# Expert weights in three buffers in place of two, with the first experts' weights requested during the memory attention

**Profiler page.** The page is one execution under the profiler, slowest core; times in us unless marked ns, Lnnn a source line. Parts: engine busy times, 40 slices in busy tenths (PEclk is TensorE's granted clock), DMA queues, the critical chain, the costliest instruction groups (busy, mean ns, idle before and its releaser), DMA issues.

```text
span 3069.2 us, 29146 instructions
## 1 busy us (share of the span) xinstructions
PE 2770.4 (90%) x10153; PEld 1295.4 (42%) x10153; DVE 1201.5 (39%) x2315; ACT 630.3 (21%) x1315; POOL 199.6 (7%) x190
## 2 busy tenths in 40 slices
PE   7899997979999999998999889999896999999993
PEld 5333444434444445555555444444454322222321
DVE  4776524534340001555555531231345333323323
ACT  1211012014340001433344330001320111111110
POOL 3232100310000000000000000000000000000002
PEclk9999998989999999999999999999896999999997
DMA  5100201121130001000000005222036799988887
GB/s 140 60 0 28 83 0 42 62 67 31 31 125 0 21 24 42 21 21 22 21 28 28 1 28 226 84 79 71 1 105 239 273 348 364 345 341 342 345 336 301
DMA packets 153027, 362.45 MB, mean 118 GB/s; under 512 B 10900, under 2 KB 58368, under 8 KB 152928
## 3 DMA queue, kind: packets, MB, share of 16 engines
q1 hardware_dynamic: 134720, 315.54, 28.0%
q0 software_dynamic: 10016, 33.11, 3.3%
q10 hardware_dynamic: 8192, 12.59, 1.1%
HBM read 316.64 MB, written 44.56 MB: 118 GB/s over the span
## 4 chain that ended last, share of the span: by engine, by line
PE 58%; DVE 14%; DMA 11%; issue 9%; ACT 4%; DVEq 2%; POOL 1%; POOLq 1%; SPq 0%; ACTq 0%
PE psum L180 41%; DMA slots<-in_w_gate_up_dram 10%; PE psum L1348 4%; PE psum L1343 3%; DVE ho_mx L1811 3%; ACT e L1639 2%; PE psum L1384 2%; DVEq L1810 2%; DVE wmix L1811 1%; PE psum L881 1%; PE psum L1379 1%; DVE wmix L2246 1%; PE psum L1008 1%; PE psum L835 1%; POOLq L692 1%
## 5 line engine op out<-in xcount | busy, mean ns | idle before, releaser
L180 PE MATMUL psum<-regA,ring 128*128 128x512 f32 x1536 | 678.4, 601 | 10.8 <-issue 5.9
L180 PE MATMUL psum<-ring,regA 128*128 128x384 f32 (+1 forms) x1280 | 463.3, 519 | 3.2 <-DVE regC L1811 1.4
L180 PEld LDWEIGHTS psum<-regA,ring 128*128 128x128 f32 x1536 | 293.1, 193 | 383.4 <-issue 380.5
L180 PEld LDWEIGHTS psum<-ring,regA 128*128 128x128 f32 x1280 | 245.0, 195 | 197.5 <-issue 74.9
L1348 PE MATMUL psum<-slots,xgT 128*64 128x512 f32 x1024 | 226.8, 595 | 0.0
L180 PE MATMUL psum<-regB,ring 128*128 128x512 f32 x512 | 221.5, 592 | 0.6 <-issue 0.6
L1343 PE MATMUL psum<-slots,xgT 128*32 128x512 f32 x1024 | 158.1, 774 | 51.4 <-DMA slots<-in_w_gate_up_dram 50.3
L180 PEld LDWEIGHTS psum<-regB,ring 128*128 128x128 f32 x512 | 97.1, 190 | 123.7 <-issue 123.7
L1348 PEld LDWEIGHTS psum<-slots,xgT 128*64 128x64 f32 x1024 | 70.7, 137 | 157.4 <-issue 157.4
L1384 PE MATMUL psum<-slots,aT 128*64 128x512 f32 x512 | 116.9, 598 | 0.0
L1639 ACT ACTIVATE e<-psum,ho_nm 128x256 f32<-128x256 f32 (+7 forms) x128 | 93.6, 736 | 105.0 <-DVE ho_nm L1811 100.5
(11 more groups left out here) (488 smaller groups left out, 2921.3 us busy)
## 6 DMA issues: line engine op xcount, KB each, us to landing
slots<-in_w_gate_up_dram SPq DMA_DIRECT2D x32, 4096.0 KB, 19.2
slots<-in_w_down_dram SPq DMA_DIRECT2D x32, 2048.0 KB, 9.3
ring<-in_w_in_dram SPq DMA_DIRECT2D x40, 512.0 KB, 5.8
ring<-in_w_in_dram SPq DMA_DIRECT2D x8, 2048.0 KB
x_scratch<-xr SPq DMA_DIRECT2D x24, 512.0 KB, 2.6
y_scratch<-zeros POOLq DMA_DIRECT2D x1, 10752.0 KB, 46.4
ring<-in_w_out_dram SPq DMA_DIRECT2D x4, 2048.0 KB
xr<-x_scratch SPq DMA_DIRECT2D x16, 512.0 KB, 3.9
```

Of the source, the lines that this page charges most:

```text
L180: last = nc.tensor.matmul(o, l, r, start=(n == 0), stop=(n == len(terms) - 1))
```

**Starting point.**

- median of three runs: 3070.48 us
- the profiled execution's own time: 3071.16 us
- its span: 3069.2 us
- TensorE (PE) busy: 2770.4 us, 90%
- VectorE (DVE) busy: 1201.5 us, 39%
- HBM traffic over the span: 118 GB/s
- page, DMA issues: gate and up weights: x32, 4096.0 KB each, 19.2 us to landing
- page, DMA issues: down weights: x32, 2048.0 KB each, 9.3 us to landing
- page, DMA issues: rows in from x scratch: x16, 512.0 KB each, 3.9 us to landing
- chain of waits: DMA of gate and up weights: 10% of the span

**Computes.**

```python
x = x + memory_cross_attention_2(x, mem, norm_cx, norm_mem, w_cq, w_ckv, cq_norm, ck_norm, w_co)
x = x + hierarchical_moe(rms_norm(x, norm_ffn), w_group, b_group, w_router, b_router, w_gate_up, w_down)
...
def expert_block(args):                     # one block of rows that chose expert e
    xb, e = args                            # xb: rows of width 1024
    gu = xb @ w_gate_up[e]                  # (1024, 1024): 4096 KB
    return (jax.nn.silu(gu[:, :512]) * gu[:, 512:]) @ w_down[e]   # (512, 1024): 2048 KB
```

**Patch.** The weights take three buffers in turn. Buffer 0 is where it was; buffer 2 is the old second one; buffer 1 is new: its gate and up weights lie where the memory attention's queries and output product were (B0), its down weights where the memory's values were. The output rows `ys` and the indices `gidx` move out of B0, and the residual rows `xf` of the end move into buffer 2. Expert 0 is requested before the wait for the end of the memory attention, ScalarE requests the down weights and the first half of gate and up of expert 1 as soon as the attention's last product is made, SyncE requests expert 2 after the router, and the second half of expert 1's gate and up once the first rows are gathered. From expert 3 on a request waits for up(e-3) and down(e-3).

```diff
-        ys = [pe_(f"ys{n}", [P, D]) for n in range(2)]
-        gidx = [pe_(f"gidx{n}", [P, 8], I32) for n in range(2)]
-        xf = [at(f"xf{n}", [P, D], S0 + 4096 * n) for n in range(NT)]
+        w_gu = [slots6[:, n, 0:2]....rearrange("p (k n) -> p k n", n=D) for n in range(2)]
+        w_dn = [slots6[:, n, 2].rearrange("p (k n) -> p k n", n=D) for n in range(2)]
+        w_gu.insert(1, at("w_gu1", [P, KT, D], B0))
+        w_dn.insert(1, at("w_dn1", [P, 4, D], S0 + 16384))
+        gidx = [at(f"gidx{n}", [P, 8], S0 + 14336 + 32 * n, I32) for n in range(2)]
+        ys = [at(f"ys{n}", [P, D], S0 + 32768 + 4096 * n) for n in range(2)]
+        xf = [at(f"xf{n}", [P, D], RING + 49152 + 4096 * n) for n in range(NT)]
...
+            def expert_load(e, buf):            # SyncE
+                r_gu, r_dn = ...
+                if not isinstance(e, int) or e >= 3:
+                    sp.wait_ge(S("up_done"), e - 2)
+                sp.dma_start(w_gu[buf], gu_rows[bass.ds(r_gu, D), :]...).then_inc(S(FULL[buf][0]), 16)
+                if not isinstance(e, int) or e >= 3:
+                    sp.wait_ge(S("down_done"), e - 2)
+                sp.dma_start(w_dn[buf], dn_rows[bass.ds(r_dn, FF), :]...).then_inc(S(FULL[buf][1]), 16)
+
+            slot_wait(sp, 0)
+            slot_wait(sp, 1)
+            slot_wait(sp, 2)
+            expert_load(0, 0)
+
             sp.wait_ge(S("co_taken"), 8)
...
-            slot_wait(sp, 0)
-            slot_wait(sp, 1)
-            slot_wait(sp, 2)
-            expert_load(0, 0, False)
             slot_wait(sp, 3)
             sp.wait_ge(once("router_done"), nth("router_done", 1))
-            expert_load(1, 1, False)
-            with sp.Fori(1, EXPERTS // 2) as i:
-                for par in range(2):
-                    expert_load(sp.snap(i * 2 + par), par, True)
+            expert_load(2, 2)
+            for par in range(2):
+                sp.wait_ge(S(f"xg_full{par}"), 16)
+            sp.dma_start(w_gu[1][:, 4:8], gu_rows[D + HALF:2 * D, :]...).then_inc(S("w_full20"), 16)
+            with sp.Fori(1, EXPERTS // 3) as i:
+                for buf in range(3):
+                    expert_load(sp.snap(i * 3 + buf), buf)
+            expert_load(EXPERTS - 2, 0)
+            expert_load(EXPERTS - 1, 1)
+
+            sp.wait_ge(S("up_done"), EXPERTS - 2)
             for t in range(NT):
                 sp.dma_start(xf[t], x3_dram[t * P:(t + 1) * P, :])...
...
-            with pe.Fori(0, EXPERTS // 2 - 1) as i:      # TensorE
-                for m in range(2):
-                    e, par = pe.snap(i * 2 + (1 + m)), 1 - m
-                    up(e, par)
+            with pe.Fori(0, (EXPERTS - 2) // 6) as i:
+                for m in range(6):
+                    e, par = pe.snap(i * 6 + (1 + m)), (1 + m) % 2
+                    up(e, par, (1 + m) % 3, i * 2 + (1 + m) // 3)
                     ...
-                    down(e - 1, 1 - par)
+                    down(e - 1, m % 3, i * 2 + m // 3)
                     turn_product(e)
...
+            act.wait_ge(S("co_ready"), 2 * MH)           # ScalarE, after the memory attention
+            act.dma_start(w_dn[1], ...[FF:2 * FF, :]...).then_inc(S("w_full22"), 16)
+            act.dma_start(w_gu[1][:, 0:4], ...[D:D + HALF, :]...).then_inc(S("w_full20"), 16)
```

More of the change, by code:

```diff
@@ L186, in program @@
         GOES_ON = {"side_done": ("bx_ready", ST), "side_copied": ("bx_taken", ST), "side_tanh": ("scanned", ST),
-                   "side_summed": ("xs_ready", 2), "edge_done": ("xs_taken", 2), "edge_copied": ("glu_ready", 2)}
+                   "side_summed": ("xs_ready", 2), "edge_done": ("xs_taken", 2), "edge_copied": ("glu_ready", 2),
+                   "w_full20": ("xin_full2", 32), "w_full22": ("xin_full3", 32)}
         def base_of(name):
@@ L398, in program, with count_full @@
         assert pe_.pos[0] <= K0
-        pe_ = area(B0)
-        ys = [pe_(f"ys{n}", [P, D]) for n in range(2)]
-        gidx = [pe_(f"gidx{n}", [P, 8], I32) for n in range(2)]
-        xf = [at(f"xf{n}", [P, D], S0 + 4096 * n) for n in range(NT)]
+        w_gu = [slots6[:, n, 0:2].rearrange("p c n -> p (c n)").rearrange("p (k n) -> p k n", n=D) for n in range(2)]
+        w_dn = [slots6[:, n, 2].rearrange("p (k n) -> p k n", n=D) for n in range(2)]
[3 more added lines that the diff above has]
+        ys = [at(f"ys{n}", [P, D], S0 + 32768 + 4096 * n) for n in range(2)]
+        assert pr.pos[0] <= S0 + 14336 and S0 + 32768 + 8192 <= TOP
+        FULL = [("w_full00", "w_full02"), ("w_full20", "w_full22"), ("w_full10", "w_full12")]
+        def count_full(buf, c, third):
+            base = base_of(FULL[buf][c]) if buf == 1 else 0
+            return third * 16 + (16 + base + (16 if buf == 1 and c == 0 else 0))
+        xf = [at(f"xf{n}", [P, D], RING + 49152 + 4096 * n) for n in range(NT)]
         yg = [[at(f"yg{m}{n}", [P, D], RING + 4096 * (4 * m + n)) for n in range(4)] for m in range(2)]
@@ L548, in _ @@
             loads[3] += 1
+            gu_rows = I["w_gate_up_2"][0].rearrange("e k n -> (e k) n")
+            dn_rows = I["w_down_2"][0].rearrange("e k n -> (e k) n")
+            def expert_load(e, buf):
+                r_gu, r_dn = (e * D, e * FF) if isinstance(e, int) else (sp.snap(e * D), sp.snap(e * FF))
+                if not isinstance(e, int) or e >= 3:
+                    sp.wait_ge(S("up_done"), sp.snap(e - 2) if not isinstance(e, int) else e - 2)
+                sp.dma_start(w_gu[buf], gu_rows[bass.ds(r_gu, D), :].rearrange("(k p) n -> p k n", p=P)
+                             ).then_inc(S(FULL[buf][0]), 16)
+                if not isinstance(e, int) or e >= 3:
+                    sp.wait_ge(S("down_done"), sp.snap(e - 2) if not isinstance(e, int) else e - 2)
+                sp.dma_start(w_dn[buf], dn_rows[bass.ds(r_dn, FF), :].rearrange("(k p) n -> p k n", p=P)
+                             ).then_inc(S(FULL[buf][1]), 16)
+            slot_wait(sp, 0)
+            slot_wait(sp, 1)
+            slot_wait(sp, 2)
+            expert_load(0, 0)
             sp.wait_ge(S("co_taken"), 8)
@@ L570, in _ @@
                                  ).then_inc(S(f"h3_stored{(t - 1) % 2}"), 16)
[L572 to L587, removed]
@@ L589, in _ @@
-            slot_wait(sp, 0)
-            slot_wait(sp, 1)
-            slot_wait(sp, 2)
-            expert_load(0, 0, False)
             slot_wait(sp, 3)
             sp.wait_ge(once("router_done"), nth("router_done", 1))
-            expert_load(1, 1, False)
-            with sp.Fori(1, EXPERTS // 2) as i:
-                for par in range(2):
-                    expert_load(sp.snap(i * 2 + par), par, True)
-            sp.wait_ge(once("over_ready"), nth("over_ready", 1))
+            expert_load(2, 2)
@@ new lines, in _ @@
+            for par in range(2):
+                sp.wait_ge(S(f"xg_full{par}"), 16)
+            sp.dma_start(w_gu[1][:, 4:8], gu_rows[D + HALF:2 * D, :].rearrange("(k p) n -> p k n", p=P)
+                         ).then_inc(S("w_full20"), 16)
+            with sp.Fori(1, EXPERTS // 3) as i:
[4 more added lines that the diff above has]
+            sp.wait_ge(S("up_done"), EXPERTS - 2)
@@ L601, in _ @@
             for t in range(NT):
                 sp.dma_start(xf[t], x3_dram[t * P:(t + 1) * P, :]).then_inc(S(f"rows_full{t % 2}"), 16)
+            sp.wait_ge(once("over_ready"), nth("over_ready", 1))
             sp.wait_ge(once("over_ready"), nth("over_ready", 1))
@@ L611, in _ @@
                     sp.wait_ge(S("down_done"), before)
[L612 to L617, removed]
+                    sp.dma_start(w_gu[0], gu_rows[bass.ds(r_gu, D), :].rearrange("(k p) n -> p k n", p=P)
+                                 ).then_inc(S("o_w_full"), 16)
+                    sp.dma_start(w_dn[0], dn_rows[bass.ds(r_dn, FF), :].rearrange("(k p) n -> p k n", p=P)
+                                 ).then_inc(S("o_w_full"), 16)
                     sp.wait_ge(S("y_taken"), made + 1)
@@ L1327, in _, with w_of, up @@
             last.then_inc(once("table_made"), 1)
[L1330 to L1337, removed]
+            def w_of(buf, c):
+                return w_dn[buf] if c == 2 else w_gu[buf][:, :, c * FF:(c + 1) * FF]
+            def up(e, par, buf, third):
                 pe.wait_ge(S("xgt_ready"), e + 1)
-                pe.wait_ge(S(f"w_full{par}0"), n16)
+                pe.wait_ge(S(FULL[buf][0]), count_full(buf, 0, third))
                 for k in range(4):
@@ L1343, in up @@
                         last = nc.tensor.matmul(pair[par][32 * q:32 * q + 32, HALF:], xgT[par][:, kk, WIDE:CAP],
-                                                w_of(par, c)[:, kk], start=(k == 0), stop=(k == 3))
+                                                w_of(buf, c)[:, kk], start=(k == 0), stop=(k == 3))
                 last.then_inc(S("side_done"), 1)
@@ L1348, in up @@
                         last = nc.tensor.matmul(pair[par][WIDE * c:WIDE * c + WIDE, 0:HALF], xgT[par][:, k, 0:WIDE],
```

(34 more changed lines are left out.)

**Effect.** Run time went down by 2.5%.

The changed kernel takes 2993.62 us, the median of four runs (2992.03 to 2995.18); the kernel before, run beside it, takes 3069.67 us. The ratio is 0.9751, with a 95% interval of 0.9735 to 0.9768. The profiled execution has a span of 2992.8 us, where that of before was 3069.2 us: 76.4 us less.

A forecast was written before the change was run, and what follows sets the result against it. Where the change acts, weight delivery was taken to bound the kernel, only because of when weights are requested. 3070.5 - 84 (30 cycles) + 4 (row tiles) = 2990 us, between 2980 and 3010 us.

The forecast's parts named there:

- weights were the limit only because they were requested late: Expert loop: every second expert waits for gate and up weights requested 20.5 us before; a third buffer removes TensorE's waits.
- the slow restarts: First products after a wait for weights: 6.41 us where 3.57 us is normal; to go with the waits.
- A cycle of 17.5 us, a saving of 84 us: Expert loop, 30 experts: each falls from 20.3 to 17.5 us, a little above both limits, 84 us less.
- The two limits: Expert loop: TensorE's unstalled cycle and the delivery of 7.08 MB at 410 GB/s both take 17.3 us.
- About 4 us of cost at the row tiles: First row tiles: expert 1's 4 MB share the engines with a row transfer of 3.9 us, costing about 4 us.
- The early request of expert 0: Before the expert loop: gains nothing of its own, as expert 0's weights weren't waited for.
- The tail: Behind the last down product: stays as it was.
- The way to the other side: Expert loop: gathers and outputs wait behind weights, still 20.3 us an expert, 3075 us in all; chance of slower 0.03.

**Why the prediction was right, with one term too small.**

The main cause, as measured: with a third weight buffer the gate and up weights are requested 34 us before TensorE wants them, where it had been 17 us for every second expert while their transfer took 20.5 us, so TensorE hardly waits any more. From the second expert's first product to the last one's the time fell from 608.6 to 523.5 us, 85.1 us less. With two buffers in turn, as before, and only the early requests kept, that stretch took 608.3 us and the kernel 3078.3 us beside 3067.1 us for the kernel before; with three buffers and no early requests it took 523.8 us. The forecast was 2990 us, the measurement 2993.6 us.

- That weights were the limit only because they were requested late: right. The waits for them fell from 50.3 us to 3.6 us, though the bytes are the same.
- That the slow restarts go too: right. The first products of an expert took 5.3 to 6.6 us after a wait and 3.57 us otherwise; their sum over 30 experts fell from 147.0 to 109.2 us, and the granted clock in the middle of the experts went from 0.91 to 1.00. The Trainium skill, "TensorE: Matmul & The Clock Gate", states in its Part 1 that the throttled clock is the default state and that activity releases it. The trace agrees: behind a wait of 3.5 us in the kernel before the granted clock was 0.50, the lower level of 1.2 GHz, and while TensorE stayed busy it was 1.00, 2.4 GHz.
- A cycle of 17.5 us, a saving of 84 us: 17.45 us and 85.1 us. TensorE's own cycle is 17.32 us. The two limits, TensorE's products and the delivery of weights, were said to tie at 17.3 us, and they do to within 4%: with half of the down weights left out the 30 cycles took 519.6 us, only 3.9 us less. But the rate was taken too high: the engines delivered 395 GB/s over 450 us and not the 410 GB/s of a few short stretches. 7.08 MB at 395 GB/s are 17.9 us, 0.6 us more than TensorE's cycle. So the lead of the queue melts away: the gate and up weights took 20.9 us to land at expert 4 and 34.0 us at expert 26, 0.6 us more with each, and waits of 1.9, 0.3 and 1.4 us return at experts 26, 28 and 29. That the cycle came out within 0.05 us of the forecast is partly luck: three buffers give a lead of 13 us, which lasts for some 22 experts, and there are only 32. Kept up for all 30 cycles, 17.9 us would save 72 us and not 84 (an estimate from these numbers).
- About 4 us of cost at the row tiles, where each tile of 128 tokens gets its residual sum and norm: this is the term that was most mis-sized. From the first row product to the first expert's first product it took 129.9 us where it took 119.4 us, 10.5 us more. The forecast had the row transfer share the engines with the 4 MB of expert 1 that ScalarE requests, and that transfer took 4.70 us in place of 4.47. What it overlooked stands before it in SyncE's queue: four small loads for the router. The issue of the third took 9.62 us in place of 2.06, so the row request left 7.5 us late, TensorE stood idle for 7.98 us in place of 0.23, and behind that its granted clock was 0.50 and its first products took 10.90 us in place of 7.96. With ScalarE's requests moved behind the second row tile that issue took 0.65 us and the stage 118.9 us.
- The early request of expert 0 gains nothing: right, and that of expert 1 neither. With both undone the 30 cycles kept their length (523.8 us). The cost hangs on the moment of ScalarE's requests for expert 1: two buffers with both early requests were 11.2 us slower than the kernel before, while with expert 0 as early and expert 1 a few microseconds later, behind the second row tile, the stage was as short as before (118.9 us).
- The tail stays: nearly. From the last expert's first product to the end it took 65.9 us and not 68.3, as that product no longer starts behind a wait (3.57 us where it took 5.34) and runs at the full clock.
- The way to the other side, where gathers and outputs queue behind weights and the engines deliver no more than before, did not come: they moved 395 GB/s where it had been 346. The gathers of rows did get slower, a median of 7.5 us to landing where it had been 6.1, but TensorE didn't wait for them, and the stores of outputs kept their 6.2 us.

Added up from the two traces: -85.1 in the 30 cycles, +10.5 at the row tiles and routing, -2.4 in the tail, and +0.6 in what lies between and before are -76.4 us.

What stays open: the step from ScalarE's 4 MB to SyncE's blocked issue is shown by removing the one and seeing the other go. Whether the many short rows of the router's weights, still queued at that moment, are needed for it was not tried. Nor do totals alone prove that the changed kernel gets faster without its early requests; the stages show it (7.7 us or 11.0 us less), while the intervals of the totals overlap. A loop of more than 32 experts, in which the engines' 17.9 us should come to set the pace, was not run either.

**What to carry to other kernels.**

When a consumer waits for transfers although the DMA engines run dry between them, compare the consumer's unstalled cycle with the bytes of a cycle at the full rate: where both are below the measured cycle, as here, one more buffer gave nearly the whole difference, and the time of the slow restarts came back with it. In a loop like this one, how far ahead a transfer can be requested is set by the number of buffers; the head start of the first transfers was worth nothing in it. Before bulk data are requested early, look at which small loads stand in another engine's queue at that moment: they are what gets late, not the transfer that you were thinking of. Take the sustained rate of the engines for a loop, not the best short stretch: where it falls just short of the consumer's cycle, the lead that the buffers give is used up bit by bit, and a loop that is long enough should come to run at the engines' pace.

**What the runs showed of the hardware.**

- A DMA issue on one engine can block on what another engine has requested. With 4 MB requested by ScalarE at 2256.5 us, SyncE's third small request took 9.62 us (9.69 and 9.45 us in the two other runs that kept this), against 0.65 us with those 4 MB moved away. The Trainium skill, "DMA: Bandwidth & Descriptors", section "Issuing engines are not separate DMA queues", states that DMAs end up on the same 16 engines and interleave, whoever starts them, and that several issuers save only the sequencers' issue time. Here a second issuer cost the first one 7.6 us of just that time.
- An issue also takes longer behind what the same engine has queued. In the expert loop of the changed kernel, where SyncE alone requests weights, the issue of gate and up weights took 0.37 us while they landed within 28 us, and 4.2 to 10.0 us once they took over 30 us; with half of the down weights left out, where they landed within 18 us, no issue of the loop took more than 0.93 us.
- The sustained rate from HBM with one core at work was 395 GB/s over 450 us at a DMA share of 1.03, gathers and stores of 96 rows among it, with stretches of 4 us up to 418. The Trainium skill, "DMA: Bandwidth & Descriptors", gives about 358 GB/s, in its section "Where 436 GB/s comes from", as the side that binds when HBM feeds the on-chip memory; the measurement is above it, and nearer to the 425 GB/s that its measured table has for one core alone.
- What a wait of TensorE costs beyond itself: 14 waits of the kernel before, 3.2 to 4.3 us each, were followed by first products of 5.3 to 6.6 us in place of 3.57, with a granted clock of 0.50 in them (read from 2715 to 2719 us). The length of the wait alone doesn't decide it: behind a wait of 1.91 us before the last expert the clock of that kernel fell to 0.50 too and these products took 5.34 us, while behind one of 1.94 us in the changed kernel it stayed at 1.00 and they took 3.64 us.
